# Copying the dilated state windows in 1 MB pieces from the projection to the end of attention

**Profile.** The page is one execution under the profiler, slowest core; times in us unless marked ns, Lnnn a source line. Parts: engine busy times, 40 slices in busy tenths (PEclk is TensorE's granted clock), DMA queues, the critical chain, the costliest instruction groups (busy, mean ns, idle before and its releaser), DMA issues.

```text
span 1271.8 us, 15534 instructions
## 1 busy us (share of the span) xinstructions
PE 1038.3 (82%) x5470; PEld 542.3 (43%) x5470; DVE 395.4 (31%) x743; ACT 175.5 (14%) x424; POOL 107.2 (8%) x157
## 2 busy tenths in 40 slices
PE   3699979985627865789946799999999999999970
PEld 2575845874412322445835233333333333333320
DVE  2037677755322221322264211111111111111118
ACT  1310121112211111110013011110101010101010
POOL 2010000000102120120000000000000000000000
PEclk9689979987756565788985699999999999999995
DMA  9937998893995685877999299999999999999932
GB/s 330 386 133 238 323 319 257 280 339 135 389 372 164 204 271 181 291 247 246 337 336 348 94 366 394 394 394 394 395 395 395 394 395 394 395 394 393 392 139 87
DMA packets 146139, 392.00 MB, mean 308 GB/s; under 512 B 9541, under 2 KB 17114, under 8 KB 145273
## 3 DMA queue, kind: packets, MB, share of 16 engines
q1 hardware_dynamic: 118866, 263.44, 57.0%
q0 software_dynamic: 23888, 81.58, 18.5%
q10 hardware_dynamic: 3344, 46.44, 10.4%
HBM read 385.69 MB, written 55.93 MB: 347 GB/s over the span
## 4 chain that ended last, share of the span: by engine, by line
PE 63%; DMA 14%; DVE 10%; SPq 6%; issue 4%; ACT 3%; POOL 0%; ACTq 0%; POOLq 0%; DVEq 0%
PE bank L679 13%; PE bank L374 10%; PE bank L697 6%; SPq L1592 6%; PE bank L661 6%; DMA ring<-in_w_exp_up_dram 5%; PE bank L384 4%; DMA ring<-in_cache_v_pages_dram 4%; DMA ring<-in_w_ada_dram 3%; PE bank L476 3%; PE bank L584 2%; PE bank L658 2%; PE bank L518 2%; PE bank L496 2%; PE bank L571 1%
## 5 line engine op out<-in xcount | busy, mean ns | idle before, releaser
L679 PE MATMUL bank<-ring,gates 128*64 128x512 f32 x1024 | 227.5, 597 | 3.0 <-DMA ring<-in_w_exp_up_dram 2.9
L679 PEld LDWEIGHTS bank<-ring,gates 128*64 128x64 f32 x1024 | 77.7, 138 | 150.2 <-issue 150.1
L374 PE MATMUL bank<-hT,ring 128*128 128x264 f32 x576 | 131.5, 391 | 0.0
L374 PEld LDWEIGHTS bank<-hT,ring 128*128 128x128 f32 x576 | 110.4, 193 | 21.5 <-issue 2.6
L697 PE MATMUL bank<-ring,gates 128*64 128x512 f32 x512 | 116.9, 599 | 0.0
L1408 DVE TENSOR_TENSOR gates<-gates,bank 128x256 f32<-128x256 f32 x32 | 13.5, 421 | 299.1 <-ACT gates L974 299.1
L1039 DVE TENSOR_TENSOR ring<-ring,qbc 128x4096 f32<-128x4096 f32 x16 | 70.8, 4423 | 109.7 <-ACTq L729 63.4
L661 PE MATMUL bank<-v,gates 128*64 128x512 f32 (+1 forms) x408 | 104.2, 630 | 0.0
L721 ACT ACTIVATE work<-bank 128x512 f32<-128x512 f32 (+6 forms) x97 | 41.6, 435 | 331.5 <-PE bank L697 247.1
L1529 POOL DMA_INDIRECT expert_rows<-work,ridx x32 | 31.5, 984 | 529.4 <-ACT work L721 393.4
L476 PE MATMUL bank<-ring 128*32 128x512 f32 x256 | 47.6, 882 | 29.6 <-DMA ring<-in_cache_v_pages_dram 29.6
(11 more groups left out here) (287 smaller groups left out, 936.3 us busy)
## 6 DMA issues: line engine op xcount, KB each, us to landing
ring<-in_w_exp_up_dram SPq DMA_DIRECT2D x32, 2048.0 KB, 21.5
ring<-in_w_exp_down_dram SPq DMA_DIRECT2D x32, 2048.0 KB, 18.4
ring<-in_w_exp_gate_dram SPq DMA_DIRECT2D x32, 2048.0 KB, 17.1
ring<-in_cache_k_pages_dram SPq DMA_DIRECT2D x128, 256.0 KB, 4.5
out_dram<-in_state_dil_kv_dram ACTq DMA_DIRECT2D x8, 4064.0 KB
ring<-in_w_ada_dram POOLq DMA_DIRECT2D x12, 2048.0 KB, 12.5
ring<-in_w_in_dram POOLq DMA_DIRECT2D x11, 2048.0 KB, 11.5
ring<-in_cache_v_pages_dram SPq DMA_DIRECT2D x64, 256.0 KB, 3.2
```

Source lines behind the costliest of these rows:

```text
L374: i = mm(bk[:, 0:NT], w[:, k, j * P:(j + 1) * P], hT3[:, k, :], start=(k == 0), stop=(k == KC - 1))
L679: i = mm(side(2, half).rearrange("p (m n) -> p m n", m=2), xT[:, 2 * (k % 4) + k // 4, :], w[:, :, k, half * 256:(half + 1) * 256], start= ...
```

**Timings so far.**

| what | value |
|---|---|
| median of 3 runs | 1273.48 us (1266.92 to 1274.02) |
| span of the profiled execution | 1271.8 us |
| PE, DVE, ACT busy | 82%, 31%, 14% |
| DMA moved | 392.00 MB, mean 308 GB/s |
| queue of the state copies (q10) | 3344 packets, 46.44 MB, 10.4% of 16 engines' span |
| first 4 MB copies issued at | 347.16 us, 461.20 us |
| all dilated 4 MB, 1 MB and 224 KB copies issued | 347.2 to 646.0 us |
| DVE L1039 waiting for K pages, 60 to 312 us | 46.1 us in 11 waits, longest 8.1 us |
| K page transfer, 256 KB, issue to landing | 4.5 us (median) |
| 800 to 1200 us (experts) | DMA share 1.04, 394 GB/s |

**Reference program.**

```python
def _dilated_sample(q, kv_all, n_buf, d, tab): ...   # attends to 129 rows of kv_all, strided by d

qa, ka, va, qb, kb, vb, ga, gb = _mixer_inputs(xs, mod_s[0], mod_s[1], w_in[l])
oa = _moba_sample(qa, ka, va, cache_k_pages[l], cache_v_pages[l], page_table, tab_a)
for g, d in enumerate(DILATIONS):                    # 1, 4, 16
    buf = dil_states[g][l]                           # (8, 128*d, 2, 4, 64) float32
    kv_all = jnp.concatenate([buf, jnp.stack([kb[:, :, hs], vb[:, :, hs]], axis=2)], axis=1)
    o, lse = _dilated_sample(q..., kv_all, buf.shape[1], d, tab_b[g])
    ds_l[g].append(kv_all[:, dseq:])                 # old rows 1.. and the new row
mix = _merge(oa, _combine_dilations(outs, lses), ga, gb, w_proj_a[l], w_proj_b[l], w_out[l])
xs = _layer_norm(ALPHA * xs + mod_s[2] * mix, ln1_g[l], ln1_b[l])
f = _hier_moe(tok, ...)                              # 32 experts, 6 MB of weights each
```

**Change tried.** The copies of all three windows are cut along their columns, at most 32 positions wide, and each piece is given its own issue with a limit of 4096 on the last dimension. There are 48 pieces: 32 of about 1 MB (window 2048), 8 of 992 KB and 8 of 224 KB. One or two are issued at the head of each projection tile from the second on (17 in all), and one or two after each attention unit (31). The three leftover strips come after the last unit.

```diff
-                for g, b in jobs:
-                    n = (P * DIL[g] - 1) // 16
...
-                    m = 16 * n * 512
-                    act.dma_start(dst[0:m].rearrange("(a m) -> a m", a=16),
-                                  src[512:512 + m].rearrange("(a m) -> a m", a=16)).then_inc(s_st, 16)
...
+            def state_piece(g, b, r0, r1):
+
+                n = (P * DIL[g] - 1) // 16
+                m = 16 * n * 512
+                src = states[g][0, b].rearrange("w a h d -> (w a h d)")[512:512 + m].rearrange("(a m) -> a m", a=16)
+                dst = st_out[g][0, b].rearrange("w a h d -> (w a h d)")[0:m].rearrange("(a m) -> a m", a=16)
+                act.dma_start(dst[:, r0 * 512:r1 * 512], src[:, r0 * 512:r1 * 512], max_dma_last_dim=4096).then_inc(s_st, 16)
...
+            pieces = [(2, b, r, min(r + 32, 127)) for b in range(NB) for r in range(0, 127, 32)] + \
+                [(1, b, 0, 31) for b in range(NB)] + [(0, b, 0, 7) for b in range(NB)]
+            given = [0]
+
+            def state_copies(n):
+
+                for g, b, r0, r1 in pieces[given[0]:given[0] + n]:
+                    state_piece(g, b, r0, r1)
+                given[0] += n
 
             for t in range(12):
+                if t >= 1:
+                    state_copies(2 if t % 2 else 1)
...
-            state_copies(0)
...
-                if n in (14, 19, 24):
-                    state_copies((14, 19, 24).index(n) + 1)
-
-
-            for part, (s_, at) in enumerate([(s_u, 2), (s_u, 6), (s_mix, 1), (s_mix, 3), (s_mix, 5), (s_mix, 7)]):
-                act.wait_ge(s_, at)
-                state_copies(4 + part)
+                state_copies(1 if n % 4 else 2)
+
+
+            assert given[0] >= len(pieces)
+            state_ends()
...
-            act.wait_ge(s_st, 16 * (3 * NB + 3))
+            act.wait_ge(s_st, 16 * (len(pieces) + 3))
```

More of the change, by code:

```diff
@@ L783, in _ @@
                 freed(("toev", n), i, s_toev)
[L786 to L793, removed]
-                for g, b in jobs:
-                    n = (P * DIL[g] - 1) // 16
-                    src = states[g][0, b].rearrange("w a h d -> (w a h d)")
-                    dst = st_out[g][0, b].rearrange("w a h d -> (w a h d)")
-                    m = 16 * n * 512
-                    act.dma_start(dst[0:m].rearrange("(a m) -> a m", a=16),
-                                  src[512:512 + m].rearrange("(a m) -> a m", a=16)).then_inc(s_st, 16)
[L801 to L806, removed]
+            def state_piece(g, b, r0, r1):
[4 more added lines that the diff above has]
+                act.dma_start(dst[:, r0 * 512:r1 * 512], src[:, r0 * 512:r1 * 512], max_dma_last_dim=4096).then_inc(s_st, 16)
@@ new lines, in state_ends @@
+            def state_ends():
+                for g in range(NG):
+                    w = P * DIL[g]
+                    n = (w - 1) // 16 * 16
+                    act.dma_start(st_out[g][0, :, n:w - 1].rearrange("b w a h d -> b (w a h d)"),
+                                  states[g][0, :, n + 1:w].rearrange("b w a h d -> b (w a h d)")).then_inc(s_st, 16)
+            pieces = [(2, b, r, min(r + 32, 127)) for b in range(NB) for r in range(0, 127, 32)] + \
+                [(1, b, 0, 31) for b in range(NB)] + [(0, b, 0, 7) for b in range(NB)]
```

**Forecast.** Copies were taken to count only through what they delay, chiefly V page waits, with the expert loop bound by its weight stream. 1273.5 - 13 - 14 + 5 + 5 = 1256 us, taken as 1259 us, range 1236 to 1286 us.

**Outcome.** The kernel now needs 1.6% more time.

The changed kernel takes 1291.94 us (median of 4 runs, 1290.25 to 1295.5) against 1270.69 us for the kernel before, measured beside it. The ratio is 1.016, with a 95% interval of 1.0125 to 1.0195: slower by 1.6%, about 21 us. The profiled execution has a span of 1288.6 us (1271.8 before).

A forecast was written before the change was run, and what follows sets the result against it.

The forecast's parts named there:

- if a third of that falls on K landings: Projection: a third of 43 us of copying delays K pages, K ends some 15 us later, plus 5 us after idle time.
- the copied volume: Projection: 17 MB of copies that it did not have before, taking 43 us to move at 394 GB/s.
- the expert loop: Expert stage: bound by its own weight stream at 394 GB/s, starting earlier by whatever is gained before it.
- The slack: Between last K half and first window product: 10.39 us of idle time hides most of a 15 us K delay.
- two waits for V pages: Chain after 4 MB copies: waits of 27.45 and 19.34 us about halve, taking off 13 and 14 us.
- 5 us for 9 MB more: Attention: about 25 MB of copies in place of 16 MB makes V halves land late, plus 5 us.
- Emptying the output projection and router: Output projection and router: taking 26 MB of copies out frees nothing, as the chain there is PE and DVE work.
- the issues on ScalarE: ScalarE: issuing the pieces takes about 0.6 us each and falls in its idle time.
- The rival that the prediction named: Projection: nearly all 43 us hits K, 33 us beyond slack, V waits shrink 15, about 1291 us; slower by over 1%: 0.22.

**Why the prediction was wrong.**

**The main cause.** The prediction said 1259 us, faster; the kernel became slower, 1291.94 us. The reason is the 17 MB of copies issued during the projection. VectorE reads the K cache there through two slots, and a slot is fetched again only once VectorE has let it go, so whatever delays a page lands on VectorE. Its waits for K pages grew from 46.1 to 82.4 us, the median page landing from 4.5 to 9.5 us, and the first product of the next phase came 35.1 us later. With these 17 pieces alone moved behind attention the waits were 45.2 us, the median landing 4.2 us, the product came at 284.9 us, and the kernel took 1265.36 us, 0.9946 of the kernel before instead of 1.016. The packet form is not the cause: with the same 48 pieces and no 4 KB limit the K waits were 84.7 us.

**The step that failed: "if a third of that falls on K landings".** The prediction put the copied volume at 43 us (17 MB at the 394 GB/s of the expert loop), but let a third of it fall on the K pages, for no reason that a row gave, and after slack charged 5 us to the total. Measured, the K waits grew by 36.3 us, over four fifths of the 43, and the K phase by 35.1 us. With 35 in place of 5 us the prediction's sum gives about 1286 us, and with the measured 14.4 us for attention 1294 us. The weight tiles were slowed too, from 11.3 to 15.2 us of landing, but they are fetched ahead, and TensorE had no wait for them in either trace: it was busy 176.0 us between 88 and 275 us, against 179.5. The K stream is the one in that stretch whose landings an engine waited for, and eleven such waits, 46.1 us in all, had already shown it. A DMA share of 0.84 there (0.91 after) did not mean that a sixth of the time was free for others: with nine of the pieces spread over the tiles 1 to 6, the other eight behind attention, the K waits were already 15.3 us longer than with none in the projection.

**The slack was misread.** The prediction set the 10.39 us that VectorE stood idle between the last K half and the first product of the next phase against the delay. Of these only 3.85 us were used up (6.54 us remained), for the rest is work that itself waits for the K stream. These rows lead to that product, at 285.60 us before and at 320.70 us after (start us, us, what):

```profile
278.64 0.36 ACTq L872
...
279.11 0.39 ACT qbc L879
...
279.54 5.51 PE bank L429 x24
```

```profile
309.74 4.43 DVE S L1045
314.26 0.39 ACT qbc L885
314.69 5.46 PE bank L429 x24
```

After the change the last K half ends at 314.2 us, ScalarE at once refills a buffer that the K products read, TensorE spreads the window queries for 5.46 us, and only then VectorE goes on. In the kernel before the last K half ended at 275.2 us, but ScalarE was issuing stores of the new value rows until 279.0 us, and this wait of some 3.85 us was the only free part of the gap. The sum is 36.3 us of waits, plus 2.8 us by which the first K product already started later (88.20 against 85.43 us, ahead of the first piece at 90.93 us), less 3.85: 35.2 us, against 35.1 us measured.

**The gain in attention was real, but smaller.** The prediction took 27 us off two waits for V pages and added 5 us for 9 MB more, a net gain of 22 us; attention became 14.4 us shorter. The two waits did shrink, the first to 19.47 us, but others came up: the chain has five V waits of 50.15 us in all instead of two of 46.8, while TensorE's idle time for them on its matmul queue fell from 29.6 to 21.4 us. Without any copies attention takes 273.6 us, so 304.4 us before and 290.0 us after hold 30.8 and 16.4 us of cost of the copies. The full gain needed both halves of the change: the same pieces without the 4 KB limit gave 314.4 us, the limit on the old 4 MB copies 296.8 us.

**What held.** Emptying the output projection and router freed 1.9 us, the expert loop took 547.5 against 549.5 us and passed on what was gained or lost before it, and the issues on ScalarE cost about 0.6 us each and nothing on the chain. The rival that the prediction named, nearly all of the 43 us on the K stream, 33 us of it beyond the slack, attention shorter by only 15, about 1291 us, is what happened in kind; slower by over 1% was given a chance of only 0.22. That it meets 1291.94 us within a microsecond is in part luck: it took 43 us and 10 us of slack where 36.3 and 3.85 were measured, and it added 18 us to 1273.5 us where the kernel became 21 us slower than the 1270.69 us measured beside it.

**The queue does not shield.** The Trainium skill, in "DMA: Bandwidth & Descriptors" under queues, rings and completion order, states that each DMA engine takes turns between the queues that have work for it. The K pages on SyncE's queue and the weight tiles on GpSimd's were both slowed by copies issued on ScalarE's (median landing 4.5 to 9.5 and 11.3 to 15.2 us), which agrees with it; no run here shows the turns themselves. The page's turn is a packet, and it is not shown that this is the packet that the profile counts. If it were, larger packets would let a copy move more in each turn; TensorE's longer waits for V pages without the limit (41.1 against 21.4 us) would agree, the K waits (84.7 against 82.4 us) hardly.

**What to carry to other kernels.**

A copy without a consumer is paid by the transfer that has no prefetch distance, so before filling a stretch with it, look for streams that reload a buffer only after its release and already show DMA waits, and charge most of the copied time to them (here 15.3 us of 23 for 9 MB, 36.3 us of 43 for 17 MB, the copied time being estimated at 394 GB/s). Idle time ahead of an operation is slack only if what ends it does not depend on the delayed stream. Place such copies where no such stream reloads: 17 MB after attention cost 1 to 3 us. Of 9 MB ahead of the K stream's reloads the median time showed nothing (1264.69 us with them, 1265.36 us without), though they still lengthened the K waits by 9.4 us in the profiled execution.

**What the runs showed of the hardware that was not expected.**

- The limit of 4096 on the last dimension, on 1 MB pieces spaced by a unit, shortened attention from 314.4 to 290.0 us and did nothing for the K phase (320.9 and 320.7 us). Why the V pages feel the packet form and the K pages do not was not tried.
- With the same limit on the old whole copies, the 992 KB copies given out behind four of 4 MB held ScalarE up to 11.6 us for one issue, and the output projection and the router became 38.7 us longer (171.0 against 132.3 us). Pieces of 1 MB with the limit, given out in threes after attention, held it up to 4.1 us; spaced by a unit, at most 0.763 us. How large a backlog it takes was not tried.
- Small spaced pieces do not make a copy free: with 17 MB of them in the projection the median landing of 256 KB K pages doubled, from 4.5 to 9.5 us, at a DMA share of 0.91 against 0.84.
